# A hybrid decoder step: the denominators' Ln three activations later, and queries in 128-row tiles with the other head's rows zero

## The chip, the cores and the metric

The kernel runs on one Trainium2 chip, as one program on its 8 cores. Each core takes half of one of the four prompts (4096 tokens, after a halo of 2048) and 16 of the 128 decode samples; the cores exchange nothing. The metric is the device time in microseconds of the slowest core. A core has five engines with queues of their own: TensorE (PE, with its weight loads shown as PEld), VectorE (DVE), ScalarE (ACT), GpSimd (POOL) and SyncE (SP, which here only starts transfers). They meet at semaphores.

## The reference, cut to what matters

```python
def banded_attention(q, k, v, slopes, sinks, max_delta, dist):
    # blocks of 128 queries, each against 256 keys: its own block and the one before
    s = jnp.einsum("nbqgrd,nbkgd->nbgrqk", qb, kk).astype(jnp.float32) * (hd ** -0.5)
    p, lse = masked_softmax(s + bias, valid[:, None, None], sink)
    o = jnp.einsum("nbgrqk,nbkgd->nbqgrd", p.astype(v.dtype), vv)

def merge_branches(x, o_a_groups, lse_a, o_b, gates, w_branch_a, w_branch_b, w_out):
    wts = jax.nn.softmax(lse_a, axis=0)          # the three groups by their denominators
    o_a = jnp.einsum("gnth,gnthd->nthd", wts.astype(o_a_groups.dtype), o_a_groups)
    a = o_a.reshape(n, t, A_WIDTH) * jax.nn.silu(z_a)
    b = o_b.reshape(n, t, B_WIDTH) * jax.nn.silu(z_b)
```

A head has 64 channels. Mixer A has 8 heads in each of three groups, whose queries read every key, every 4th, or every 16th position; mixer B has 8 heads with 2 key heads and a sink added to each denominator. Queries and keys are RMS-normalised per head. The kernel computes exp(score/8) times a table of masks and ALiBi factors, without a maximum, and gets numerator and denominator from one matmul: beside 64 columns of values stand 64 columns of ones. The three groups of mixer A then need only be added before the division.

## The kernel before, in words

**Layout.** Activations stand transposed: 128 partitions hold the 64 channels of one head (rows 0 to 63, `H0`) and of the next (rows 64 to 127, `H1`). Four such pairs (c = 0 to 3) make 8 heads. A query tile `QR[i]` is 128 rows by 512 tokens, `q3T` 128 by 2048.

**Stages.** Up to 206 us the halo is normalised and projected. Stage A (206 to 1410 us) runs mixer A: for each pair c and each half of 2048 tokens, the units of the stride-16 group, then four windows of 512 tokens with the units of the other two groups. A unit is one projection of 512 tokens by 8 matmuls (L1141; values L1138 in 128-column pieces), then, for a query or key: Square on ScalarE (L1357), a matmul that sums squares (L1152), Ln and Exp on ScalarE (L1385, L1389), and the product on VectorE (L1535). Queries of the strided groups go by way of a tile `SQ` and are sorted by residue by a copy on GpSimd (L1792). Stage B (1410 to 1733 us) does mixer B in 8 windows, with small steps for the decode samples woven in. The rest gates, merges and multiplies by the output matrix, and runs the decode samples; the change does not touch it.

**A score tile** is 512 columns of scores: TensorE multiplies keys by queries (L1179), with 64 rows of both, those of the head; ScalarE takes the exponential (L1404), VectorE multiplies by the mask (L1575), TensorE multiplies by the values (L1199) into bank UA for the first head, UB for the second. A band tile has matmuls of 128, 256 and 128 columns, a strided tile four of 128. Stage A has 128 tiles of stride 16, 128 of stride 4 and 128 band tiles, stage B 128 band tiles.

**The end of a group** (`fin`). In stage A, VectorE adds bank and stride-16 part (L1582) for each head. At the second head ScalarE takes Ln of the denominators in two halves (L1416, L1417), which also brings each head's denominator to its numerator's rows, then Exp of its negative (L1421), and GpSimd multiplies with the gate (L1799) and the numerators (L1805, L1808). In stage B, VectorE copies the numerator's half from the bank (L1588), ScalarE reads the other half of the bank for Ln (L1429), and TensorE waits for both before it writes the bank again; GpSimd then multiplies (L1799, L1810).

**The order.** `make_order` writes one list that all engines follow, each taking its own steps, strictly in order. `spread` then moves the later steps of a chain on ScalarE (`rsq` is L1389, `silu2`, `silu3`, `finx` is L1421) behind the next step in which ScalarE has work; what is still due is flushed at the sixth matmul of a unit. `PS` has three banks for projections, three for scores and sums, two for UA and UB.

## Time and profile before

| | us |
|---|---|
| median of 3 runs | 2263.51 |
| lowest, highest | 2255.23, 2271.31 |
| profiled execution, its own time | 2244.81 |
| its span on the slowest core (core 3) | 2243.2 |
| spans of the 8 cores | 2224.5 to 2243.2 |

The profile is one execution, 1.6 us longer as a whole than its span and 18.7 us (0.8%) below the median of the runs shown. Busy times are sums over an engine, and ends of matmuls are modelled; what a tile costs TensorE is therefore read from one start to the next. PEclk is the granted clock as a share of 2.4 GHz; its two levels are 1.2 and 2.4 GHz, and a mean of 0.93 is a mixture of both.

### The profile page before, as it was taken

Reading aid. Unit: us, or ns where it says so; the run is one execution under the profiler, and the core shown is the slowest. Engines: PE = TensorE matmul, PEld = TensorE weight load, DVE = VectorE, ACT = ScalarE, POOL = GpSimd, SP = SyncE. Lnnn points to the kernel's source line nnn. Section 1 sums busy time; section 2 is a strip of 40 time slices with the busy share of each in tenths; the row PEclk is TensorE's granted clock in tenths of the full one; section 3 lists DMA queues with packets and bytes.
Section 4 is the critical chain, followed back from the end, with each engine's and each line's share of the span. In section 5 each row is a group of like instructions: output and inputs, shape, how many; then the busy total and the mean of one; then the engine's idle time right before and its main releaser. Section 6 shows DMA issues by size and latency. Waiting matters only on the chain.

```text
span 2243.2 us, 44235 instructions; the slowest of 8 cores (2224.5 to 2243.2 us)
## 1 busy us (share of the span) xinstructions
PE 1866.2 (83%) x14352; PEld 1059.9 (47%) x14352; DVE 1232.4 (55%) x1948; ACT 1187.6 (53%) x2190; POOL 432.6 (19%) x513
## 2 busy tenths in 40 slices
PE   3677676888899968988869898884887899999996
PEld 1454453554555536555445554442443445444443
DVE  3544355545455534555525556673774677667763
ACT  3544365667476745767637685785887111111110
POOL 1132102113112221121311212331223011111111
PEclk8798887999899988999979998897998999999998
DMA  7597766789857895659866688797455577666765
GB/s 177 146 219 202 143 160 136 150 171 184 183 163 154 177 200 140 172 144 207 160 151 172 167 173 188 155 167 161 141 169 135 162 212 226 203 211 200 198 181 150
DMA packets 133134, 387.66 MB, mean 173 GB/s; under 512 B 15392, under 2 KB 87600, under 8 KB 128656
## 3 DMA queue, kind: packets, MB, share of 16 engines
q10 hardware_dynamic: 5680, 178.06, 32.8%
q1 hardware_dynamic: 97024, 119.95, 19.8%
q0 software_dynamic: 30208, 86.82, 17.7%
q8 instruction: 124, 2.03, 0.4%
q14 instruction: 98, 0.80, 0.2%
HBM read 360.08 MB, written 230.06 MB: 263 GB/s over the span
## 4 chain that ended last, share of the span: by engine, by line
PE 60%; ACT 11%; issue 9%; DVE 8%; DMA 8%; ACTq 1%; another core or an unknown queue 1%; POOL 0%; DVEq 0%; SPq 0%; POOLq 0%
PE ps L1141 19%; PE ps L1252 9%; PE ps L1138 8%; PE ps L1199 6%; PE ps L1179 5%; PE ps L1271 5%; PE ps L1284 4%; PE ps L1152 2%; DMA rw<-win 2%; DMA sa<-ra 2%; ACT nl L1385 2%; DVE pt L1575 2%; DMA xT<-scr_x 2%; ACT expt L1404 2%; ACT sq L1357 1%
## 5 line engine op out<-in xcount | busy, mean ns | idle before, releaser
L1141 PE MATMUL ps<-xT,rw 128*128 128x512 bf16 x2368 | 629.3, 401 | 52.5 <-DMA xT<-scr_x 34.4
L1575 DVE TENSOR_TENSOR pt<-expt,mask 128x512 bf16<-128x512 f32 x512 | 379.1, 756 | 228.8 <-ACT expt L1404 207.7
L1141 PEld LDWEIGHTS ps<-xT,rw 128*128 128x128 bf16 x2368 | 235.7, 104 | 291.4 <-issue 100.0
L1404 ACT ACTIVATE expt<-ps 128x512 f32<-128x512 f32 x512 | 298.8, 602 | 94.2 <-PE ps L1179 87.0
L1357 ACT ACTIVATE sq<-ps 128x512 bf16<-128x512 f32 x257 | 151.4, 589 | 222.1 <-PE ps L1141 221.2
L1385 ACT ACTIVATE nl<-ps,epsS 128x512 f32<-128x512 f32 x257 | 175.8, 684 | 150.0 <-PE ps L1152 143.0
L1138 PE MATMUL ps<-rw,xT 128*128 128x128 bf16 x3328 | 224.0, 226 | 12.4 <-issue 11.0
L1138 PEld LDWEIGHTS ps<-rw,xT 128*128 128x128 bf16 x3328 | 212.7, 121 | 20.7 <-issue 14.5
L1199 PE MATMUL ps<-pt,rd 128*128 128x128 bf16 (+1 forms) x1280 | 186.7, 277 | 12.4 <-DVE pt L1575 6.5
L1792 POOL COPY ra<-sq 128x512 bf16<-128x512 bf16 x64 | 67.1, 1048 | 650.2 <-DVE sq L1535 575.7
L1179 PE MATMUL ps<-ra,rd 64*128 64x128 bf16 (+1 forms) x1280 | 157.1, 237 | 38.5 <-DVE ra L1614 25.8
L1152 PE MATMUL ps<-sq,bonesB 128*128 128x512 bf16 x257 | 99.0, 385 | 101.4 <-ACT sq L1357 98.2
L1389 ACT ACTIVATE nl<-nl 128x512 f32<-128x512 f32 x257 | 161.5, 628 | 7.7 <-ACT nl L1385 0.8
L1799 POOL TENSOR_TENSOR ld<-ld,ra 128x512 f32<-128x512 f32 x64 | 76.0, 1187 | 458.0 <-ACT ld L1421 429.0
L1252 PE MATMUL ps<-xT,rc 128*128 128x512 bf16 x640 | 151.8, 384 | 10.0 <-DVE ra L1566 5.5
L1476 ACT ACTIVATE rw<-rw 128x8 f32<-128x8 f32 x64 | 13.3, 208 | 261.1 <-DVE rw L1676 261.1
L1179 PEld LDWEIGHTS ps<-ra,rd 64*128 64x128 bf16 x1280 | 77.2, 104 | 150.6 <-issue 138.1
L1199 PEld LDWEIGHTS ps<-pt,rd 128*128 128x128 bf16 x1280 | 101.0, 109 | 71.5 <-issue 56.2
L1271 PE MATMUL ps<-rw,rb 128*128 128x512 bf16 x512 | 122.6, 383 | 6.0 <-DVE rd L1636 6.0
L1284 PE MATMUL ps<-ra,rd 128*128 128x512 bf16 x512 | 121.4, 382 | 4.5 <-DVE ld L1641 3.8
L1535 DVE SCALAR_TENSOR_TENSOR rd<-ps,qkgS,nl 128x512 bf16<-128x512 f32 (+2 forms) x90 | 65.1, 723 | 97.1 <-ACT nl L1389 96.2
L1535 DVE SCALAR_TENSOR_TENSOR sq<-ps,qkgS,nl 128x512 bf16<-128x512 f32 x64 | 48.1, 751 | 121.9 <-ACT nl L1389 121.8
(172 smaller groups left out, 2500.2 us busy)
## 6 DMA issues: line engine op xcount, KB each, us to landing
xT<-scr_x SPq DMA_DIRECT2D x40, 1024.0 KB, 10.5
sa<-ca ACTq DMA_DIRECT2D x32, 1020.0 KB, 8.9
ra<-ca POOLq DMA_DIRECT2D x48, 512.0 KB, 6.4
rw<-win POOLq DMA_DIRECT2D x72, 256.0 KB, 13.9
rb<-x SPq DMA_DIRECT2D x32, 512.0 KB, 6.1
rb<-xh SPq DMA_DIRECT2D x16, 512.0 KB, 7.5
scr_x<-xT POOLq DMA_DIRECT2D x8, 1024.0 KB, 9.3
scr_ab<-ra SPq DMA_DIRECT2D x64, 128.0 KB, 5.3
```

The costliest lines, as they stand in the source:

```text
L1138: ins = pe.matmul(bank[:, 128 * i:128 * i + 128], lhsT=x_of(u)[:, k, off:off + step * 127 + 1:step], rhs=wt[:, k, :], start=(k == 0), stop ...
L1141: ins = pe.matmul(bank[:, 0:u.ncols], lhsT=wt[:, n, :], rhs=rhs, start=(n == 0), stop=(n == 7))
L1179: ins = pe.matmul(PS[3 + u.st][:, c0:c0 + w], lhsT=kap[rows, :], rhs=qap[rows, :], start=True, stop=True)
L1199: ins = pe.matmul(o(ub), lhsT=vap[:, 0:128] if u.h == 0 else vap[:, 64:192], rhs=PT[u.t % 4][:, c0:c0 + w], start=u.first and i == 0, stop ...
L1252: ins = pe.matmul(PS[u.bank][:, :], lhsT=WG[u.j][:, n, :], rhs=xT[:, n, 512 * u.w:512 * u.w + 512], start=(n == 0), stop=(n == 7))
L1271: ins = pe.matmul(PS[4 + half][:, :], lhsT=(WPA, WPB)[half][:, k, 128 * u.j:128 * u.j + 128], rhs=AB[u.gw % 2][:, 4 * half + k, :], start= ...
L1284: ins = pe.matmul(PS[UA if u.half == 0 else UB][:, :], lhsT=MIX[u.gw % 2][:, n, 128 * u.b:128 * u.b + 128], rhs=WOUT[:, n, 512 * u.half:51 ...
L1357: act.activation(out=SQ[u.si][:, 0:u.ncols], in_=PS[u.bank][:, 0:u.ncols], func=AF.Square).then_inc(s_sq, 1)
L1385: act.activation(out=nl[:, 0:u.ncols], in_=PS[3 + u.st][:, 0:u.ncols], func=AF.Ln, bias=epsS[:, 0:1], scale=1.0).then_inc(s_ln, 1)
L1389: act.activation(out=nl[:, 0:u.ncols], in_=nl[:, 0:u.ncols], func=AF.Exp, scale=-0.5).then_inc(s_rn, 1)
L1404: act.activation(out=EXPT[u.t % 3][:, :], in_=PS[3 + u.st][:, :], func=AF.Exp, scale=0.125).then_inc(s_exp, 1)
L1575: dve.tensor_tensor(out=PT[u.t % 4][:, :].rearrange("p (a c) -> p a c", c=256), in0=EXPT[u.t % 3][:, :].rearrange("p (a c) -> p a c", c=25 ...
```

## The change

Queries are kept in twice as many columns: `QR[i]` is now 128 by 2 by 512. Part 0 holds the first head's queries in rows 0 to 63 and zeros in rows 64 to 127, part 1 the second head's with zeros above. The score matmul takes all 128 rows of keys and queries; the other head's keys meet zeros. The zeros are written once, by four memsets on VectorE ahead of the first strided query. VectorE writes a plain query in two halves of 64 rows, GpSimd sorts a strided one in two. Columns and number of matmuls stay.

The Ln of denominators becomes a step of its own, `finl`, that `spread` puts behind the third following step in which ScalarE has work, and no longer flushes at a unit's sixth matmul; Exp (`finx`) follows one such step later. It is pulled forward only ahead of a gate that needs its buffer, or when a second group ends. Stage B takes the same form as stage A: VectorE copies the whole bank, Ln reads that copy for both heads, TensorE waits for the copy alone, and GpSimd multiplies in two halves. `BKF`, `BKO` and `BVO` move into space shared with `q3T`, and so wait for the last score of stage A.

```diff
-    RA = Region("ra", 32 * 1024)
+    RA = Region("ra", 42 * 1024)
     xTh = RA.carve([128, 8, SBT], BF16)
     RA.reset()
     O3 = RA.many(2, [128, SBT], F32)
-    q3T = RA.carve([128, SBT], BF16)
-    QR = RA.many(6, [128, 512], BF16)
+    q3T = RA.carve([128, 2, SBT], BF16)
+    QRA = RA.carve([128, 12, 512], BF16)
+    QR = [QRA[:, 2 * i:2 * i + 2, :] for i in range(6)]
...
+    BKF, BKO, BVO = CT[1][:, 0:512], CT[1][:, 512:640], CT[1][:, 640:768]
...
-                uq1 = norm_unit((k, CH_Q(1, c)), xfill[w], "x", 0, [(ALL, QR[q1])], q_tile=qr_tile[q1])
-                uq2 = norm_unit((k, CH_Q(2, c)), xfill[w], "x", 2, qdst=QR[q2].rearrange("p (r i) -> p r i", r=4), step=4, q_tile=qr_tile[q2])
+                uq1 = norm_unit((k, CH_Q(1, c)), xfill[w], "x", 0, [(H0, QR[q1][H0, 0, :]), (H1, QR[q1][H1, 1, :])], q_tile=qr_tile[q1])
+                uq2 = norm_unit((k, CH_Q(2, c)), xfill[w], "x", 2, qdst=QR[q2].rearrange("p h (r i) -> p h r i", r=4), step=4, q_tile=qr_tile[q2])
...
-        return what in ("score", "kout") or (what == "fin" and (u.kind != "A" or u.h == 1))
+        return what in ("score", "kout") or (what == "fin" and u.kind == "ev3")
 
     def spread(steps):
 
         out, due = [], []
-
-        def advance():
-            what, u = due.pop(0)
+        after = {"silu2": "silu3", "finl": "finx"}
+
+        def advance(i):
+            what, u, k = due.pop(i)
             out.append((what, u, 0))
-            if what == "silu2":
-                due.append(("silu3", u))
+            if what in after:
+                due.append([after[what], u, 1])
 
         for step in steps:
             what, u, n = step
-            if (what == "mm" and n == 5) or (what == "post" and u.kind not in ("norm", "silu")) or what in ("kout", "piece", "send"):
+            if what in ("piece", "send") or (what == "post" and u.kind in ("fload", "abl", "sstart", "merge")):
                 while due:
-                    advance()
+                    advance(0)
+            elif (what == "mm" and n == 5) or (what == "post" and u.kind not in ("norm", "silu")) or what == "kout":
+                while any(d[0] not in ("finl", "finx") for d in due):
+                    advance(next(i for i, d in enumerate(due) if d[0] not in ("finl", "finx")))
+            fins = [d[1] for d in due if d[0] in ("finl", "finx")]
+            must = u.sz_fin if what == "post" and u.kind == "silu" else fins[0] if what == "fin" and len(fins) > 1 else None
+            while any(d[1] is must for d in due):
+                advance(next(i for i, d in enumerate(due) if d[1] is must))
             out.append(step)
-            if has_act(what, u) and due:
-                advance()
+            if has_act(what, u):
+                for d in due:
+                    d[2] -= 1
+                ready = [i for i, d in enumerate(due) if d[2] <= 0]
+                if ready:
+                    advance(ready[0])
             if what == "norm":
-                due.append(("rsq", u))
+                due.append(["rsq", u, 1])
             elif what == "post" and u.kind == "silu":
-                due.append(("silu2", u))
+                due.append(["silu2", u, 1])
             elif what == "fin" and u.kind in ("A", "B") and u.h == 1:
-                due.append(("finx", u))
+                due.append(["finl", u, 3])
         while due:
-            advance()
+            advance(0)
...
-                rows = H0 if u.h == 0 else H1
+                q.wait_ge(s_qzero, 4)
                 for ks, kap, qap, c0, w in u.s:
-                    ins = pe.matmul(PS[3 + u.st][:, c0:c0 + w], lhsT=kap[rows, :], rhs=qap[rows, :], start=True, stop=True)
+                    ins = pe.matmul(PS[3 + u.st][:, c0:c0 + w], lhsT=kap, rhs=qap, start=True, stop=True)
...
-                        if old.kind == "B":
-                            q.wait_ge(s_ldl, old.ln + 1)
...
-            elif what == "fin" and u.kind == "A" and u.h == 1:
+            elif what == "finl":
                 ld, t0, t1 = LD[u.li], TT[u.other.ti], TT[u.ti]
                 q.wait_ge(s_tta, u.q + 1)
-                if u.ai_old is not None:
-                    q.wait_ge(s_asm, grp(u.ai_old).f + 1)
-                act.activation(out=ld[H0, :], in_=t0[H1, :], func=AF.Ln).then_inc(s_ldl, 1)
-                act.activation(out=ld[H1, :], in_=t1[H0, :], func=AF.Ln).then_inc(s_ldl, 1)
+                if u.li_old is not None:
+                    q.wait_ge(s_asm, grp(u.li_old).f + 1)
+                if u.kind == "A":
+                    act.activation(out=ld[H0, :], in_=t0[H1, :], func=AF.Ln).then_inc(s_ldl, 1)
+                    act.activation(out=ld[H1, :], in_=t1[H0, :], func=AF.Ln).then_inc(s_ldl, 1)
+                else:
+                    q.wait_ge(s_skx, 2)
+                    act.activation(out=ld[H0, :], in_=t0[H1, :], func=AF.Ln, bias=skW[H1, u.c:u.c + 1]).then_inc(s_ldl, 1)
+                    act.activation(out=ld[H1, :], in_=t1[H0, :], func=AF.Ln, bias=skW[H0, u.c:u.c + 1]).then_inc(s_ldl, 1)
             elif what == "finx":
                 ld = LD[u.li]
-                q.wait_ge(s_ldl, u.ln + (2 if u.kind == "A" else 1))
+                q.wait_ge(s_ldl, u.ln + 2)
                 act.activation(out=ld[:, :], in_=ld[:, :], func=AF.Exp, scale=-1.0).then_inc(s_ldx, 1)
-            elif what == "fin" and u.kind == "B":
-                ld = LD[u.li]
-                ub, R, X = (UA, H0, H1) if u.h == 0 else (UB, H1, H0)
-                q.wait_ge(s_pv, u.t + 1)
-                q.wait_ge(s_skx, 2)
-                if u.li_old is not None:
-                    q.wait_ge(s_asm, grp(u.li_old).f + 1)
-                act.activation(out=ld[R, :], in_=PS[ub][X, :], func=AF.Ln, bias=skW[X, u.c:u.c + 1]).then_inc(s_ldl, 1)
...
+                if u is first_q:
+                    q.wait_ge(s_proj, last_halo + 1)
+                    for i, R in ((0, H1), (1, H0)):
+                        dve.memset(q3T[R, i, :], 0.0).then_inc(s_qzero, 1)
+                        dve.memset(QRA[R, i:12:2, :], 0.0).then_inc(s_qzero, 1)
...
-                dve.tensor_copy(out=TT[u.ti][R, :], in_=PS[ub][R, :]).then_inc(s_tta, 1)
+                dve.tensor_copy(out=TT[u.ti][:, :], in_=PS[UA if u.h == 0 else UB][:, :]).then_inc(s_tta, 1)
...
-                    pool.tensor_copy(out=u.qdst, in_=SQ[u.si][:, :].rearrange("p (i r) -> p r i", r=u.step)).then_inc(s_qre, 1)
+                    qsrc = SQ[u.si][:, :].rearrange("p (i r) -> p r i", r=u.step)
+                    pool.tensor_copy(out=u.qdst[H0, 0], in_=qsrc[H0]).then_inc(s_qr0, 1)
+                    q.wait_ge(s_qr0, u.r + 1)
+                    pool.tensor_copy(out=u.qdst[H1, 1], in_=qsrc[H1]).then_inc(s_qre, 1)
...
-                if u.kind == "A":
-                    pool.tensor_tensor(out=a[H0, :], in0=TT[u.other.ti][H0, :], in1=ld[H0, :], op=ALU.mult).then_inc(s_as0, 1)
-                    n_as0 += 1
-                    q.wait_ge(s_as0, n_as0)
-                    pool.tensor_tensor(out=a[H1, :], in0=TT[u.ti][H1, :], in1=ld[H1, :], op=ALU.mult).then_inc(s_asm, 1)
-                else:
-                    pool.tensor_tensor(out=a[:, :], in0=TT[u.ti][:, :], in1=ld[:, :], op=ALU.mult).then_inc(s_asm, 1)
+                pool.tensor_tensor(out=a[H0, :], in0=TT[u.other.ti][H0, :], in1=ld[H0, :], op=ALU.mult).then_inc(s_as0, 1)
+                n_as0 += 1
+                q.wait_ge(s_as0, n_as0)
+                pool.tensor_tensor(out=a[H1, :], in0=TT[u.ti][H1, :], in1=ld[H1, :], op=ALU.mult).then_inc(s_asm, 1)
...
+                q.wait_ge(d_bo[0], 16)
+                q.wait_ge(d_bo[1], 16)
```

TensorE's own order is the same before and after. ScalarE's moves. In stage A, at the group's end of the window that is finished near 511 us, it was (`sq`, `nl`: the norm's tiles; `expt`: exponentials of scores; `ld`: the denominators; `rb`: copies for outputs; `sa` from `ca`: a transfer that ScalarE starts):

```order
L1404 ACTIVATE expt<-ps 128x512 x2
L1416 ACTIVATE ld<-tt 64x512
L1417 ACTIVATE ld<-tt 64x512
L1421 ACTIVATE ld<-ld 128x512
L1385 ACTIVATE nl<-ps,epsS 128x512
L1357 ACTIVATE sq<-ps 128x512
L1389 ACTIVATE nl<-nl 128x512
L1404 ACTIVATE expt<-ps 128x512
```

and is now:

```order
L1405 ACTIVATE expt<-ps 128x512 x2
L1386 ACTIVATE nl<-ps,epsS 128x512
L1357 ACTIVATE sq<-ps 128x512
L1390 ACTIVATE nl<-nl 128x512
L1405 ACTIVATE expt<-ps 128x512
L1386 ACTIVATE nl<-ps,epsS 128x512
L1390 ACTIVATE nl<-nl 128x512
L1366 ACTIVATE rb<-ps 128x512
L1418 ACTIVATE ld<-tt 64x512
L1419 ACTIVATE ld<-tt 64x512
L1400 ACTIVATE rb<-ps 128x128
L1427 ACTIVATE ld<-ld 128x512
```

The two Ln and the Exp stand seven activations later, and the next unit's Square comes right behind one Ln of the norm.

In stage B, a group in the later half of the stage, ScalarE's order was:

```order
L1404 ACTIVATE expt<-ps 128x512
L1375 ACTIVATE nl<-nl,oneS 128x512
L1429 ACTIVATE ld<-ps,skW 64x512
L1379 ACTIVATE nl<-nl 128x512
L1357 ACTIVATE sq<-ps 128x512
L1404 ACTIVATE expt<-ps 128x512 x2
L1429 ACTIVATE ld<-ps,skW 64x512
L1421 ACTIVATE ld<-ld 128x512
L1385 ACTIVATE nl<-ps,epsS 128x512
```

and is now:

```order
L1405 ACTIVATE expt<-ps 128x512
L1376 ACTIVATE nl<-nl,oneS 128x512
L1380 ACTIVATE nl<-nl 128x512
L1357 ACTIVATE sq<-ps 128x512
L1405 ACTIVATE expt<-ps 128x512 x2
L1386 ACTIVATE nl<-ps,epsS 128x512
L1390 ACTIVATE nl<-nl 128x512
L1405 ACTIVATE expt<-ps 128x512 x2
L1357 ACTIVATE sq<-ps 128x512
L1422 ACTIVATE ld<-tt,skW 64x512
L1423 ACTIVATE ld<-tt,skW 64x512
```

The Ln that stood inside the group, one behind each head, stand together behind it.

VectorE at the first strided queries, now (`rc`: keys, `sq`: queries that GpSimd sorts); before, the same rows without the memsets:

```order
L1539 SCALAR_TENSOR_TENSOR rc<-ps,qkgS,nl 128x512
L1525 MEMSET ra 64x2048
L1526 MEMSET ra 64x6x512
L1525 MEMSET ra 64x2048
L1526 MEMSET ra 64x6x512
L1539 SCALAR_TENSOR_TENSOR sq<-ps,qkgS,nl 128x512
```

Four instructions are put ahead of the first strided query's product, and of all that VectorE does behind it.

## Rows read from the trace of the kernel before

**Rows 1.** The page's first line and part 1: busy time, share, instructions.
```profile
span 2243.2 us, 44235 instructions; the slowest of 8 cores (2224.5 to 2243.2 us)
PE 1866.2 (83%) x14352; PEld 1059.9 (47%) x14352; DVE 1232.4 (55%) x1948; ACT 1187.6 (53%) x2190; POOL 432.6 (19%) x513
```

**Rows 2.** Windows: stages A and B, then three of 50 us inside.
```profile
core 3: us, PE busy (x) PEld busy (x) DVE busy (x) ACT busy (x) POOL busy (x), PEclk, DMA share, GB/s
410.00:1410.00 1000.00, 867.58 (x7302) 530.22 (x7301) 506.18 (x751) 648.93 (x1144) 205.02 (x196) 0.93 0.75 170
1410.00:1733.00 323.00, 246.97 (x1670) 120.69 (x1669) 201.72 (x339) 251.10 (x438) 91.52 (x86) 0.90 0.66 156
606.00:656.00 50.00, 48.52 (x459) 31.07 (x458) 28.30 (x43) 39.90 (x69) 5.67 (x5) 1.00 0.69 183
1606.00:1656.00 50.00, 43.73 (x289) 20.79 (x287) 37.76 (x63) 45.58 (x81) 14.73 (x12) 1.00 0.58 173
306.00:356.00 50.00, 36.99 (x264) 21.84 (x264) 25.62 (x33) 29.32 (x58) 2.90 (x6) 0.80 0.40 116
```

**Rows 3.** Page part 4: the chain that ended last, by engine.
```profile
PE 60%; ACT 11%; issue 9%; DVE 8%; DMA 8%; ACTq 1%; another core or an unknown queue 1%; POOL 0%; DVEq 0%; SPq 0%; POOLq 0%
```

**Rows 4.** Timeline, TensorE (start us, us): a stride-16 tile, a band tile.
```profile
905.76 0.59 PE L1141 MATMUL ps<-xT,rw 128*128 128x512 bf16 x2
906.28 0.46 PE L1179 MATMUL ps<-ra,rc 64*128 64x128 bf16 x4
906.68 0.40 PE L1199 MATMUL ps<-pt,rc 128*128 128x128 bf16 x4
906.91 1.89 PE L1141 MATMUL ps<-xT,rw 128*128 128x512 bf16 x8
...
923.53 0.40 PE L1199 MATMUL ps<-pt,rd 128*128 128x256 bf16 x3
923.86 0.39 PE L1179 MATMUL ps<-ra,rd 64*128 64x128 bf16 x3
924.19 0.40 PE L1199 MATMUL ps<-pt,rd 128*128 128x256 bf16 x3
924.42 1.46 PE L1141 MATMUL ps<-xT,rw 128*128 128x512 bf16 x6
```

**Rows 5.** Timeline, TensorE: three score tiles in a row, both heads.
```profile
247.85 0.78 PE L1179 MATMUL ps<-ra,rc 64*128 64x128 bf16 x12
```

**Rows 6.** Page part 5: VectorE's mask multiplication, one per score tile.
```profile
L1575 DVE TENSOR_TENSOR pt<-expt,mask 128x512 bf16<-128x512 f32 x512 | 379.1, 756 | 228.8 <-ACT expt L1404 207.7
```

**Rows 7.** Waits of TensorE, stage A: us in total, times, longest.
```profile
PE ps L1152 <- ACT sq L1357: 45.7, 24, 2.7
PE ps L1141 <- DMA xT<-scr_x: 34.4, 3, 17.5
```

**Rows 8.** Waits of ScalarE, stage A, the row of the Ln.
```profile
ACT ld L1416 <- DVE tt L1582: 55.4, 30, 3.7
```

**Rows 9.** Timeline, one group's end in stage A; brackets are idle before.
```profile
511.21 0.63 ACT L1416 ACTIVATE ld<-tt 64x512 f32<-64x512 f32 x1 [1.73 <-DVE tt L1582]
514.53 0.38 PE L1152 MATMUL ps<-sq,bonesB 128*128 128x512 bf16 x1 [1.66 <-ACT sq L1357]
```

**Rows 10.** Waits of TensorE, stage B.
```profile
PE ps L1179 <- DVE ra L1614: 25.8, 2, 25.5
PE ps L1152 <- ACT sq L1357: 15.2, 12, 2.6
```

**Rows 11.** VectorE's groups, shapes apart: busy us, mean ns, idle before.
```profile
L1535 DVE SCALAR_TENSOR_TENSOR rd<-ps,qkgS,nl 64x512 bf16<-64x512 f32 x16 | 12.0, 750 | 8.4 <-ACT nl L1389 8.2
L1541 DVE COPY rd<-rd 64x512 bf16<-64x512 bf16 x8 | 2.3, 290 | 0.1
```

**Rows 12.** GpSimd's groups, same columns.
```profile
L1792 POOL COPY ra<-sq 128x512 bf16<-128x512 bf16 x64 | 67.1, 1048 | 650.2 <-DVE sq L1535 575.7 <-PE ps L1141 72.9 <-POOL ra L1808 0.6
L1805 POOL TENSOR_TENSOR ra<-tt,ld 64x512 bf16<-64x512 f32 x32 | 41.8, 1305 | 8.6 <-POOL ld L1799 8.6
```

41 lines of the change are left out of this document (15 added, 26 removed).

## The prediction, as put on record before the changed kernel had run

> **What bounds the kernel now.** I read the page first, then the chain of waits, the windows by stage, and the timeline around single score tiles. TensorE is busy 83% of the span, VectorE 55%, ScalarE 53% [rows 1], and 60% of the chain that ended last is TensorE's own work [rows 3]. Averages hide that the stages differ. In stage A, TensorE is busy 868 of 1000 us and ScalarE 649; in stage B, TensorE 247 of 323 and ScalarE 251 [rows 2]. In a dense stretch of A (606 to 656 us) it is 48.5 against 39.9 of 50: TensorE's to bound, with ScalarE close. In the dense stretch of B (1606 to 1656 us) ScalarE has 45.6 of 50 [rows 2]. So a shorter TensorE helps in A, and hardly in B.
>
> **What a score tile costs TensorE.** Starts of matmuls tell it. Values times probabilities, 128 rows and 512 columns in all, take from 906.68 to 906.91, which is 0.23 us. The stride-16 score tile before it, also 512 columns but 64 rows, takes from 906.28 to 906.68, 0.40 us; and it begins 0.52 us behind two matmuls of 512 columns (905.76), which at twice 0.22 (0.23 less the small border) are 0.44. So this tile loses 0.17 inside and at its end and 0.08 to 0.09 ahead of it, 0.26 in all [rows 4]. The band tile: 0.33 from the values before (923.53) to it (923.86), 0.33 from it to the next values (924.19), against 0.23 from there to 924.42: 0.10 and 0.10, together 0.20 [rows 4]. Borders between groups of 128 rows show no such loss; what is common to the four lossy borders is that 64 rows meet 128. The tile of stride 4 lies between, and I take 0.21.
>
> **The drain removed.** There are 512 tiles [rows 6]; the code makes 128 of stride 16, 128 of stride 4, and 128 band tiles in A, 128 in B. Stage A: 128 x 0.26 + 128 x 0.21 + 128 x 0.20 = 86 us; stage B: 128 x 0.20 = 26 us. With 128 rows everywhere each border should look like that at 906.91. What of it reaches the end: in A, TensorE still waits for a Square 45.7 us and for transfers 34.4 us [rows 7], and near such a wait a shorter matmul only waits longer; ScalarE has room (39.9 of 50 even in the dense stretch), but not in every microsecond. I take 0.8 of 86, **69 us**; bounds 40 and 86. In B ScalarE could give back at most 4.4 of each 50 us [rows 2], over the some 270 us that are dense 24 us, and an in-order engine is never filled. I take **8 us**; bounds 0 and 26. The 25.8 us that TensorE stands for VectorE's L1614 in B [rows 10] is a decode step that waits for a transfer, and stays.
>
> **Ln later, stage A.** ScalarE stood 55.4 us, 30 times, at L1416 for VectorE's addition [rows 8]. One case: 1.73 us idle, then Ln, and three more activations before the Square that TensorE needs, and TensorE stands 1.66 us at L1152 [rows 9]. All Squares together cost it 45.7 us in 24 waits [rows 7], nearly one for each group. Moved, Ln is passed by the Square, and the addition is done by the time it comes. Some of the 45.7 is ScalarE's plain backlog, so I take 0.7 of it, **33 us**; bounds 10, and 50 if the chain behind L1416 also shortens.
>
> **Ln later, stage B.** TensorE waits 15.2 us for Squares there [rows 10], ScalarE does the same number of activations, and nothing is added; what is won is in the 8 us above.
>
> **What is added.** (1) VectorE writes 64 plain queries (32 in A, 32 in B) in two instructions. 64 rows take 750 ns [rows 11], as 128 rows do, so 64 x 0.75 = 48 us more on an engine that is busy 506 of 1000 us in A and 202 of 323 in B [rows 2]. The hiding work is TensorE's next unit; without it each would cost 0.75. The copy of a whole bank instead of a half is as long, rows not counting. (2) GpSimd sorts 64 queries in two copies: 64 x 1.05 = 67 us more; and 32 times in B one more product, at 1.30 us 42 us [rows 12]. It is busy 433 of 2243 us [rows 1]. In front of a strided tile the second copy delays the queries by 1.05 us; plain tiles come first in a window and hide it. Behind a copy on GpSimd stand weight loads and the products of a group. For (1) and (2) together I take **5 us** on the path, a twentieth of 157; bounds 0 and 40. (3) Four memsets, 2 x (2048 + 3072) = 10240 elements per partition, 20 times the 512 of a copy of 290 ns [rows 11]: **6 us** ahead of VectorE's chain at 216 us, where TensorE waits for VectorE anyway; bounds 3, and 15 at the 0.75 us of a product for every 512. (4) Faster matmuls reach a tile of `xT` sooner, but the load takes as long: 3 waits of 34.4 us now [rows 7], and I add **7 us**, a fifth of them again; bounds 0 and 20. (5) `BKF` and its like wait for the last score of A, which lies one window behind: nothing; if the last score came late, one wait of a microsecond.
>
> **Sum.** 69 + 8 + 33 - 5 - 6 - 7 = 92 us. Against the profiled execution: 2244.8 - 92 = 2153 us. The median of the runs shown is 18.7 us above that execution, so I forecast **2171 us**. All bounds at their worst give 40 + 0 + 10 less 40, 15 and 20, a loss of 25 us; all at their best 86 + 26 + 50 less 3, a gain of 159. They will not fall together; a third of the way to either end gives 2150 to 2210 for this case, and as the largest term is bounded tightest I take 2145 to 2205.
>
> **A rule against the change.** Stage A begins with three tiles in a row, of which the third belongs to the other head; they take 0.78 us for 12 matmuls or 1536 columns [rows 5], where 3 x 0.23 is 0.69; nothing overlaps, the two halves of the rows never work side by side. The Trainium skill (TensorE: Matmul & The Clock Gate, section Packing small matmuls) says the opposite of what is done here: leave small contractions in separate row groups, as they then run at the same time. If that were at work here, half of 512 x 0.22 = 113 us of columns, 56 us, would be hidden now and lost by padding; the trace does not show it.
>
> **The rivals.** (a) ScalarE takes over in A as well. With A 100 us shorter, it would be busy 649 of 900 us, 72%, and in single stretches all of the time; VectorE's double writes stand in the same loop. Gain 45 us: 2218. For it: waits for Squares exist now. Against: 39.9 of 50. (b) More than summed: all 112 us of drain and the 45 of waits go, the clock follows, and costs stay hidden; gain 135: 2128. For it: the clock was 1.00 where TensorE was busiest (606 to 656 us) and 0.80 where it was busy 37.0 of 50 (306 to 356 us) [rows 2]. (c) It does not do what it says: the border loss comes not from rows but from a change of operands, and stays. Only Ln's 33 less 18 of costs: 2248. Against: the borders of the two 128-row groups in rows 4. (d) **Slower.** TensorE's clock falls: wherever TensorE stood before, the stretch behind it is at 1.2 GHz more often, and if matmuls that end sooner only leave longer stands for ScalarE, stages A and B could run at the 0.80 of 306 to 356 us instead of 0.92 [rows 2]. TensorE's 1115 busy us there would become 1115 x 0.92/0.80, 167 us more: 2263.5 - 92 + 167 = 2338. It decides from a mean of 0.85, where the gain is used up. Against: a stand costs more clock than a border, and stands should get fewer. (e) The two halves do overlap somewhere now, slower too: 56 us of hidden columns lost, and of the rest only Ln's 33 less 18: 2263.5 + 56 - 15 = 2304; rows 5 speak against.
>
> **How the numbers follow.** Forecast 0.62; (a) 0.17; (b) 0.09; (c) 0.05; (d) 0.05; (e) 0.02. A measurement of this kernel tells about 1%, 23 us, from no change. Faster by over 1% (below 2241): forecast, (a), (b), less a tail of 0.01: 0.87. Within 1%: (c) and that tail with part of (d) where the clock falls less: 0.08. Slower: 0.05. The range holds the forecast's own range, (a) and most of (b): 2128 to 2235.
>
> **What would show it.** Starts in the timeline: score tile to values 0.23 us, not 0.33 to 0.40, and 0.22 x 2 ahead of it. ScalarE's wait for `tt` near zero, TensorE's wait for Squares in A near 15 us. Stage A about 100 us shorter, B about 10, the rest unchanged at 510 us. Busy VectorE 48 to 55 us higher, GpSimd 109. Mean clock 0.92 or more. Wrong if the borders stay, if TensorE's wait for Squares grows past 45 us, or if B gets longer because queries come late.

## The result, and the profile after

The changed kernel takes 2286.31 us, the median of 3 runs (2285.14 to 2297.38), against 2263.51 before: 1.0119 times as long, with a 95% interval of 1.0081 to 1.0158. The forecast was 2171 (2128 to 2235), so it is 115 us out, and the sign is wrong.

The page's first line, two lines of its part 1 and the chain by engine, to set beside [rows 1, 3]:

```profile
span 2295.8 us, 44401 instructions; the slowest of 8 cores (2273.8 to 2295.8 us)
PE 1782.2 (78%) x14352; PEld 1089.3 (47%) x14352; DVE 1302.5 (57%) x2016; ACT 1181.4 (51%) x2188; POOL 537.3 (23%) x609
...
PE 48%; ACT 13%; DMA 12%; issue 12%; DVE 10%; another core or an unknown queue 2%; ACTq 1%; POOL 1%; SPq 1%; DVEq 0%; POOLq 0%
```

TensorE is busy 84 us less, as meant, and the kernel is still longer: TensorE's share of the chain fell from 60 to 48%, transfers' rose from 8 to 12%. The same windows as in [rows 2]:

```profile
core 3: us, PE busy (x) PEld busy (x) DVE busy (x) ACT busy (x) POOL busy (x), PEclk, DMA share, GB/s
410.00:1410.00 1000.00, 803.96 (x7476) 548.64 (x7474) 549.50 (x809) 656.55 (x1161) 266.12 (x261) 0.93 0.80 172
1410.00:1733.00 323.00, 219.04 (x1446) 124.88 (x1444) 206.84 (x324) 217.72 (x389) 112.68 (x96) 0.86 0.64 139
606.00:656.00 50.00, 47.70 (x487) 33.85 (x485) 30.88 (x46) 41.61 (x72) 5.39 (x7) 0.98 0.80 195
1606.00:1656.00 50.00, 36.72 (x243) 21.25 (x243) 35.13 (x54) 37.30 (x67) 18.64 (x15) 0.90 0.40 109
```

In stage A the same 1000 us hold 7476 matmuls instead of 7302, only 2% more, though TensorE was busy 64 us less for them. In stage B TensorE and ScalarE are busy a smaller share (219 and 218 of 323 us instead of 247 and 251), and the clock is 0.86 instead of 0.90.

The drain is gone, though. TensorE's timeline (start, us, then the instructions), a stride-16 tile between projections and values, and two band tiles:

```profile
897.33 0.59 PE L1144 MATMUL ps<-xT,rw 128*128 128x512 bf16 x2
897.76 0.41 PE L1182 MATMUL ps<-ra,rc 128*128 128x128 bf16 x4
898.00 0.39 PE L1200 MATMUL ps<-pt,rc 128*128 128x128 bf16 x4
...
902.85 0.38 PE L1182 MATMUL ps<-ra,rd 128*128 128x128 bf16 x3
903.07 0.39 PE L1200 MATMUL ps<-pt,rc 128*128 128x128 bf16 x4
903.29 0.38 PE L1182 MATMUL ps<-ra,rd 128*128 128x128 bf16 x3
903.51 0.39 PE L1200 MATMUL ps<-pt,rc 128*128 128x128 bf16 x4
```

Two projections take 0.43 to the tile, the stride-16 tile 0.24, the band tile 0.22; before they took 0.52, 0.40 and 0.33 [rows 4].

**Where the time stands.** The table is worked out from the records, on all 8 cores (median). Stage A begins with the first projection of a window and ends with the 384th Exp of scores, stage B with the 512th. Within a stage the time from each matmul's start to the next is split: its columns at 2.4 GHz; the same again where the granted clock was 1.2 GHz (cold); what is left, if it is over 150 ns, a wait; if less, a border.

| us | before | after | old form in B | before, no copies | after, no copies | old form in B, no copies |
|---|---|---|---|---|---|---|
| A: all | 1170 | 1169 | 1141 | 1117 | 1045 | 1043 |
| A: cold, waits, borders | 60, 202, 117 | 55, 269, 40 | 54, 251, 40 | 46, 154, 118 | 37, 167, 41 | 36, 168, 40 |
| B: all | 335 | 379 | 334 | 307 | 361 | 301 |
| B: cold, waits, borders | 15, 91, 26 | 40, 137, 2 | 13, 117, 2 | 14, 63, 27 | 38, 118, 2 | 11, 86, 2 |
| last stage | 518 | 531 | 516 | 509 | 520 | 510 |

(The last four columns are experiments, told below. In this table the last stage ends with the last matmul; where the text gives a last stage, it ends with the last instruction, 4 or 5 us later: 522 before, 536 after.) Borders fell by 77 us in A and 24 in B, 101 together. Everything else in the result is what took their place. The profiled execution of the changed kernel is the slowest of its three, 11 us above the median, and its stage A is on the long side: four experiments that have the same stage A, and differ from it only in B, show 1138, 1139, 1142 and 1144 us. So by those four A did gain, by 26 to 32 us; B lost 44 and the last stage 13.

Waits of TensorE after (us in total, times, longest) from 410 to 1410 us and then from 1410 to 1733, beside [rows 7, 10]:

```profile
PE ps L1144 <- DMA xT<-scr_x: 61.6, 5, 17.6
PE ps L1141 <- DMA rw<-win: 13.3, 2, 12.5
PE ps L1155 <- ACT sq L1357: 8.9, 17, 1.1
...
PE ps L1200 <- DVE tt L1591: 29.0, 16, 2.7
PE ps L1182 <- DVE ra L1617: 27.3, 2, 26.8
PE ps L1182 <- ACT expt L1405: 13.2, 13, 2.5
PE ps L1155 <- ACT sq L1357: 8.9, 3, 4.6
```

Squares cost 8.9 instead of 45.7, as meant; transfers of `xT` cost 61.6 instead of 34.4, and weights 13.3. In B a new row leads: values wait for VectorE's copy of the bank, 29.0 us. But this row is not what sets the changed kernel apart. The experiment with the old form in B, told below, shows it too over the same stretch:

```profile
PE ps L1212 <- DVE tt L1608: 23.8, 17, 1.7
```

Over this stretch it was 4.5 us before and is 23.9 with only the queries changed, so it came with the 128-row queries; that TensorE now reaches the bank sooner would explain it.

### The profile page after: what moved, and what is told of

It reads as the page before. It is cut to its first block, busy times and chain, and to the rows that moved or that the text cites. A ratio compares the mean times of both kernels' runs of the same rounds, so it can differ in the third digit from the quotient of the medians.

```text
span 2295.8 us, 44401 instructions; the slowest of 8 cores (2273.8 to 2295.8 us)
## 1 busy us (share of the span) xinstructions
PE 1782.2 (78%) x14352; PEld 1089.3 (47%) x14352; DVE 1302.5 (57%) x2016; ACT 1181.4 (51%) x2188; POOL 537.3 (23%) x609
## 4 chain that ended last, share of the span: by engine, by line
PE 48%; ACT 13%; DMA 12%; issue 12%; DVE 10%; another core or an unknown queue 2%; ACTq 1%; POOL 1%; SPq 1%; DVEq 0%; POOLq 0%
PE ps L1144 16%; PE ps L1253 8%; PE ps L1141 6%; PE ps L1272 4%; DMA rw<-win 4%; PE ps L1200 3%; PE ps L1284 3%; PE ps L1182 3%; DMA sa<-ra 2%; ACT expt L1405 2%; PE ps L1155 2%; DMA xT<-scr_x 2%; DVE pt L1579 2%; ACT nl L1386 2%
## 5 line engine op out<-in xcount | busy, mean ns | idle before, releaser
L1144 PE MATMUL ps<-xT,rw 128*128 128x512 bf16 x2368 | 642.9, 407 | 91.5 <-DMA xT<-scr_x 61.6
L1579 DVE TENSOR_TENSOR pt<-expt,mask 128x512 bf16<-128x512 f32 x512 | 397.4, 791 | 227.0 <-ACT expt L1405 218.0
L1386 ACT ACTIVATE nl<-ps,epsS 128x512 f32<-128x512 f32 x257 | 176.3, 686 | 224.3 <-PE ps L1155 222.2
L1141 PE MATMUL ps<-rw,xT 128*128 128x128 bf16 x3328 | 224.9, 227 | 40.5 <-DMA rw<-win 13.3
L1796 POOL COPY ra<-sq 64x512 bf16<-64x512 bf16 x64 | 65.5, 1024 | 631.7 <-DVE sq L1539 512.5
L1182 PE MATMUL ps<-ra,rd 128*128 128x128 bf16 (+1 forms) x1280 | 156.6, 240 | 54.7 <-DVE ra L1617 27.3
L1539 DVE SCALAR_TENSOR_TENSOR ra<-ps,qkgS,nl 64x512 bf16<-64x512 f32 (+1 forms) x129 | 96.6, 749 | 145.7 <-ACT nl L1390 134.1
L1390 ACT ACTIVATE nl<-nl 128x512 f32<-128x512 f32 x257 | 161.3, 628 | 7.7 <-ACT nl L1386 0.8
L1182 PEld LDWEIGHTS ps<-ra,rd 128*128 128x128 bf16 x1280 | 105.8, 109 | 112.2 <-issue 75.6
L1474 ACT ACTIVATE rw<-rw 128x8 f32<-128x8 f32 x64 | 13.3, 208 | 272.7 <-DVE rw L1679 272.7
L1200 PEld LDWEIGHTS ps<-pt,rd 128*128 128x128 bf16 x1280 | 116.7, 111 | 71.2 <-issue 62.2
## 6 DMA issues: line engine op xcount, KB each, us to landing
xT<-scr_x SPq DMA_DIRECT2D x40, 1024.0 KB, 15.2
```

The lines of the kernel that those rows point to most:

```text
L1141: ins = pe.matmul(bank[:, 128 * i:128 * i + 128], lhsT=x_of(u)[:, k, off:off + step * 127 + 1:step], rhs=wt[:, k, :], start=(k == 0), stop ...
L1144: ins = pe.matmul(bank[:, 0:u.ncols], lhsT=wt[:, n, :], rhs=rhs, start=(n == 0), stop=(n == 7))
L1182: ins = pe.matmul(PS[3 + u.st][:, c0:c0 + w], lhsT=kap, rhs=qap, start=True, stop=True)
L1200: ins = pe.matmul(o(ub), lhsT=vap[:, 0:128] if u.h == 0 else vap[:, 64:192], rhs=PT[u.t % 4][:, c0:c0 + w], start=u.first and i == 0, stop ...
L1386: act.activation(out=nl[:, 0:u.ncols], in_=PS[3 + u.st][:, 0:u.ncols], func=AF.Ln, bias=epsS[:, 0:1], scale=1.0).then_inc(s_ln, 1)
L1390: act.activation(out=nl[:, 0:u.ncols], in_=nl[:, 0:u.ncols], func=AF.Exp, scale=-0.5).then_inc(s_rn, 1)
```

## Theories and experiments

**T1:** in stage A transfers take the gain; the bulk copies of the decode caches, which ScalarE issues along the whole kernel (177, of them 123 in A), hold up the loads of `xT` and weights. **T2:** stage B's growth comes from the new form of a group's end there. Rivals: the doubled writes of queries, or the clock as a whole. Under T2 four mechanisms compete: the ring of four `tt`, GpSimd's second product (P), the place of Ln and Exp in ScalarE's order (O to O4), and Ln reading the copy instead of the bank (O5). In what follows a ratio is to the kernel before, run beside it on the same chip (medians 2247 to 2254 us), so 0.010 is 22.5 us; B is the stage's median over cores.

### The parts by themselves

Only the queries change:

```diff
-                    ins = pe.matmul(..., lhsT=kap[rows, :], rhs=qap[rows, :], ...)
+                    ins = pe.matmul(..., lhsT=kap, rhs=qap, ...)
```

> Only the queries change (128-row tiles, zeros, doubled writes); Ln stays where it was before and stage B keeps its old end of a group. Theory T2 (the new end of a group in stage B costs the 44 us by which B grew): B is 315 to 335 us here (before 334, changed kernel 378). Theory T1 (stage A is paced by something other than TensorE, most likely transfers): A stays within 10 us of 1170 although TensorE's starts show the drain gone; the whole is 2235 to 2265. Rival R1 (the doubled writes of queries are what slows the kernel): B is 365 or more, the whole 2280 or more. Rival R2 (the clock pays for it): the mean granted clock falls to 0.905 as in the changed kernel and A and B both lose.

Measured: 0.9891 (0.9851 to 0.9930), 25 us faster. A 1153, B 331, last stage 517. B did not grow: the doubled writes are not what slows it, and the clock is 0.921, not 0.905. R1 and R2 fall. But A gained only 17 us. T1 had said at most 10, and 2235 us or more for the whole, so it missed its own bounds here; what took the drain's gain in this kernel is read from the waits below.

Only Ln and the end of a group change (`finl` in the order, bank copied whole, two products):

> Only Ln and the end of a group change; queries stay in 64-row halves. T2: B is 370 to 390 us (as much as in the changed kernel or more, since the drain is still there), TensorE waits for the copy of a bank about 20 times in B, the whole is 2285 to 2310. R1: B stays at 330 to 340 and the whole at 2240 to 2265. For stage A, T1 says 1160 to 1175; the prediction's step (33 us for Ln later) would give about 1137.

Measured: 1.0221 (1.0161 to 1.0281). A 1167, B 373, last stage 534. The new form lengthens B by 39 us, and the last stage by 12, without any change of the queries. T2 holds.

The changed kernel with the old end of a group in B alone:

```diff
-                act.activation(out=ld[H0, :], in_=t0[H1, :], func=AF.Ln, bias=...)   # both heads, from tt, later
+                act.activation(out=ld[R, :], in_=PS[ub][X, :], func=AF.Ln, bias=...) # each head, from the bank, at its end
```

> The changed kernel with stage B's end of a group as before (Ln from the bank at once, half a bank copied, one product per group); queries 128 rows, Ln late in stage A only. T2: B is 310 to 335 us, the whole 2225 to 2245. R1: B stays at 365 or more, the whole 2275 or more. The end stage tells whether its 14 us more in the changed kernel belong to the end of a group (back to 522) or to the queries and the moved buffers (stays at 536).

Measured: 0.9816 (0.9780 to 0.9852), 2213.57 us, faster than both kernels and than the 2225 to 2245 expected. A 1142, B 333, last stage 521. Both the 44 us of B and the growth of the last stage belong to the end of a group.

Ln later in A alone:

> The kernel before with nothing but Ln three activations later in stage A; queries in 64-row halves and the old end of a group in B. The prediction's term was 33 us. From the difference of the kernel with the old form in B (0.982) and that with only the queries changed (0.989), 17 us. If the two changes share the gain, since one shortens TensorE and the other ScalarE's stands, it is less alone: 0 to 10 us, the whole 2240 to 2250. If the terms are independent, 12 to 22 us, the whole 2228 to 2238.

Measured: 0.9959 (0.9919 to 0.9998), 9 us. Behind 128-row queries the same edit is worth 0.9891 less 0.9816, 17 us. The intervals do not separate the two.

What the drain and the doubled writes are worth: 128-row queries prepared, but score matmuls of 64 rows; and each query written once, with 128-row matmuls.

> The kernel with only the queries changed, but its score matmuls again take the 64 rows of the head: zeros, doubled writes on VectorE and GpSimd and the larger buffers stay, the drain comes back. Against the kernel with only the queries changed (2227, ratio 0.989) it gives what the removed drain is worth, against the kernel before what the doubled writes cost. The prediction's terms: the drain 77 us, the doubled writes 5 and the memsets 6, so 2262 to 2270 here and 2185 for the other. If transfers take the gain in stage A, the drain is worth 30 to 50 us here and the writes cost 5 to 15: 2255 to 2275. If the doubled writes are what eats the gain, this kernel is at 2290 or more.

> The kernel with only the queries changed, but each query is written once, 128 rows into the first part; the second part stays zero, so the second head's scores are left out of the computation and its outputs are not the reference's. Score matmuls take 128 rows. It is the drain removed with no doubled writes. If the doubled writes cost little on the path (the prediction said 5 us), it is 0 to 15 us faster than with them: 2212 to 2227. If they eat the gain, it is 30 us or more faster: under 2197.

Measured: 1.0023 (0.9990 to 1.0057) and 0.9824 (0.9748 to 0.9899). By the first kernel the doubled writes, sorts and memsets cost 5 us (between -2 and 13); by the second, which keeps the memsets, writes and sorts alone cost 15, with an interval from -4 to 34. The drain is worth 1.0023 less 0.9891, 30 us (18 to 42 by the two intervals), of 101 us of borders that went.

### Where stage A's gain went

Both kernels without the bulk copies (the expectation calls them 123; that is stage A's share, all 177 are left out):

```diff
-                act.dma_start(out=RCOPY[u][1], in_=RCOPY[u][0]).then_inc(d_bulk, 16)
```

> The kernel before without the 123 bulk copies of the decode caches (they are left out, so the cache outputs are not the reference's). It sets the ground for the same edit of the changed kernel. Theory T1 (transfers pace stage A): A falls from 1170 to 1120 or less, waits for xT from 34 us to under 10. Rival to T1 (the engines in lockstep pace it): A within 20 us of 1170.

> The changed kernel without the bulk copies, again with the cache outputs left out. T1: A is now 60 us or more shorter than in the kernel before without bulk copies, since the transfers that took the gain are gone; TensorE waits under 15 us for xT. Rival to T1: A is only 10 to 35 us shorter than there, as with the bulk copies, and TensorE waits in many places for VectorE and ScalarE instead. B is 35 to 50 us longer than there in both theories.

Measured: 0.9552 (0.9524 to 0.9580) and 0.9513 (0.9489 to 0.9536). Now A is 1117 before and 1045 after, 72 us shorter: with borders 77 us less, only 13 us more of waits stand against it, where with copies there were 49 to 67. TensorE's wait for `xT` is gone from both. Landing times show why; the transfers of stage A (size, median us from issue to landing), first before and after as they are, then both without copies:

```profile
xT<-scr_x SPq DMA_DIRECT2D x27, 1024.0 KB, 11.3
rw<-win POOLq DMA_DIRECT2D x43, 256.0 KB, 20.0
```

```profile
xT<-scr_x SPq DMA_DIRECT2D x28, 1024.0 KB, 15.2
rw<-win POOLq DMA_DIRECT2D x43, 256.0 KB, 22.3
```

```profile
xT<-scr_x SPq DMA_DIRECT2D x28, 1024.0 KB, 5.8
rw<-win POOLq DMA_DIRECT2D x43, 256.0 KB, 5.5
```

```profile
xT<-scr_x SPq DMA_DIRECT2D x30, 1024.0 KB, 6.2
rw<-win POOLq DMA_DIRECT2D x43, 256.0 KB, 6.1
```

A megabyte of `xT` lands in 5.8 us alone and in 11.3 beside the copies; after the change, with the same copies in less of TensorE's time, in 15.2. T1 holds for the two edits together. What the copies cost is 101 us before (2250 less 2149); it rises to 135 with the old form in B (0.9816 less 0.9216, the second measured next).

Leaving out the copies also spares ScalarE their issue, some 0.52 us each. That is not what is gained: TensorE's waits for ScalarE in A are as long without them. The waits of TensorE in A by what ended them (us in total, medians over the 8 cores, worked out from the records):

| | ScalarE | VectorE | `xT` and weights |
|---|---|---|---|
| before | 65 | 60 | 29 |
| 64-row score matmuls, doubled writes | 67 | 70 | 25 |
| only the queries | 89 | 77 | 33 |
| only Ln later in A | 30 | 71 | 57 |
| old form in B | 40 | 102 | 64 |
| changed kernel | 40 | 103 | 75 |
| before, no copies | 65 | 60 | 0 |
| old form in B, no copies | 41 | 99 | 0 |

So the drain's gain, by itself, went mostly into waits for ScalarE (67 to 89), and less into transfers (25 to 33). Ln later took 49 us of waits for ScalarE away behind it (89 to 40), and there transfers (33 to 64) and VectorE (77 to 102) took most of that. On its own, Ln later shortened the waits for ScalarE by 35 us, and waits for transfers grew by 28. Neither edit by itself was run without the copies.

The same with the old form in B:

> The kernel with the old end of a group in stage B, without the bulk copies (all 177 are left out, so the cache outputs are not the reference's). Against the kernel before without bulk copies (2148.5, ratio 0.955). If the terms add up as read so far, A is 1045, B 300 to 308, the last stage 514: the whole 2070 to 2085, 64 to 78 us less than the kernel before without copies, of which the prediction's drain and Ln in stage A were 102 less 18. If B's form was not independent of the copies, B stays above 320 and the whole above 2095.

Measured: 0.9216 (0.9180 to 0.9253), 2070.56 us: A 1043, B 300, last stage 514. Against the kernel before without copies that is 0.0336, 76 us less; with copies the same two edits are worth 41. The prediction's drain and Ln in A less what is added, 102 less 18, is 84; A is 74 us shorter here (1117 less 1043), where with the copies it is 28. Where transfers stand aside, its sum for A is 10 us off.

Do the copies cost by their place or by their number? First fewer beside the reloads of `xT`, more elsewhere in A:

```diff
+                    u.copyw = (1.8, 1.8, 0.4, 0.0)[w]     # windows; stride-16 units of keys and queries: 0.0
```

> The kernel with the old end of a group in stage B (2213.6, ratio 0.982), and the bulk copies placed otherwise in stage A: as many as before within 10, but none beside the units that follow or precede a reload of the x windows (stride-16 units and the fourth window of 512 tokens; few in the third), and more in the first two windows. T1 with its place (the copies cost where four megabytes of x are reloaded at once): the long bursts of A (142 to 146 us) fall to 130 or less, the waits for xT from 38 us to under 15, A by 25 to 50 us, the whole to 2165 to 2195. Rival (the copies cost by their number, wherever they stand, through weights and small transfers): A within 10 us of 1141, the whole within 15 of 2213.

Measured: 0.9857 (0.9758 to 0.9956); A 1147. A is eight bursts of 48 score tiles, one for each pair c and half of the tokens. The three long ones behind the first fell from 141 to 146 us to 124 to 127, the first rose from 221 to 228, and the short ones from 121 to 124 to 131 to 141: what one gains the other pays. `xT` no longer stands among the first waits, but weights do (29.9 us in 3 waits). The place as T1 had it is not it. That leaves the rival, number, which holds for A; its whole is 2 us outside what it said, as B and the last stage grew by 12 and 10. It is not clean either: by the trace this kernel has 115 copies in A instead of 123, and A is 6 us longer. Then fewer copies in A, by a larger weight of the last stage: 97 at 0.75, and 114 at 0.4.

```diff
-... copyw=0.25     # units of the last stage
+... copyw=0.75     # in the other kernel 0.4
```

> The kernel with the old end of a group in stage B, with the bulk copies shared out otherwise: about 96 instead of 123 in stage A, 57 instead of 24 in the last stage. By the two runs without copies and those with them, a copy in stage A costs about 97/123 = 0.8 us; in the last stage 24 copies cost 5 to 10 us, 0.2 to 0.4 each. T1 by number: A falls by 20 us to about 1120, the last stage grows by 7 to 13, the whole is 2195 to 2210. Rival (the last stage is as full of transfers as A: its writes and x loads get late): the last stage grows by 25 or more, the whole is 2213 or more.

> The kernel with the old end of a group in stage B (ratio 0.982), with some ten bulk copies moved from stage A to the last stage. With 27 fewer copies A was 53 us shorter (2.0 us each), and the last stage, with 33 more, 99 us longer. If A's price is even (2.0 us each) and the last stage's is low at first, A falls by 18 us, the last stage grows by 5 to 12, the whole is 2200 to 2210. If the last stage pays 3 us each from the first on, it grows by 33 and the whole is 2225 or more.

Measured: 1.0009 (0.9985 to 1.0034) with A 1088, B 322, last stage 620; and 0.9773 (0.9734 to 0.9812), 2193.88 us, with A 1110, B 331, last stage 533. So 26 copies fewer shorten A by 53 us and 33 more lengthen the last stage by 99; 9 fewer shorten A by 31 and 11 more lengthen the last stage by 12. My price of 0.2 to 0.4 us for a copy in the last stage was an average taken for a margin. These stage times are of one execution each, and A with one and the same code ranged from 1138 to 1170 us, so the 31 us for 9 copies are weak evidence. The last kernel has the lowest time of those that leave nothing out, 2.3% below the kernel before; against the old form in B with its copies as they were, 0.0043 or 10 us, the intervals do not separate it.

### What lengthens stage B

Six buffers `tt` instead of four, in the kernel with only Ln late:

> As the kernel with only Ln late, with six buffers tt instead of four, so that in B the copies of a group may run three groups deep instead of two. T2a (the ring of tt is what makes TensorE wait for the copy in B): B is 30 us or more shorter than with four buffers, the whole 2250 to 2270. T2b (the ring is not it, the steps come late in the order of ScalarE and VectorE): B within 8 us of the kernel with four buffers, the whole 2280 to 2305.

Measured: 1.0174 (1.0115 to 1.0233), B 372 against 373. The ring is not it.

One product of GpSimd instead of two:

> The changed kernel, but in stage B GpSimd makes one product of 128 rows per group instead of two of 64 rows; it reads one buffer tt for both heads, so the first head's numerators in B are left out and its outputs there are not the reference's. Everything else is as in the changed kernel. Theory P (the second product costs: beside a product of GpSimd, VectorE's mask product takes 0.95 to 1.65 us instead of 0.68, and tt is held longer): B goes from 378 to 335 to 350 us, the mask product in B from 804 to about 740 ns, the whole to 2240 to 2255. Theory O (the place of Ln and Exp in ScalarE's order, and TensorE waiting for the copy, cost): B stays at 365 or more, the whole at 2270 to 2290.

Measured: 1.0095 (1.0066 to 1.0124), B 377. The mask product became shorter (mean in B 748 ns instead of 804), B did not. P falls.

Ln one activation later instead of three:

> The changed kernel, but in stage B the two Ln come one activation after the group's end instead of three; the products of GpSimd stay split. Theory P: B stays within 10 us of 378, the whole at 2275 to 2295. Theory O, in the form that the delay of three is what makes the queries late: B falls below 360, the whole to 2250 to 2268. A third outcome, B longer than 385, would say that ScalarE now stands for the copy of the bank, as it stood for the addition in stage A before.

Measured: 1.0167 (1.0134 to 1.0200), B 386. It is the third outcome by 1 us, and the interval overlaps the changed kernel's; but its reason shows in the trace. from 1400 to 1700 us ScalarE's Ln waits 41.9 us for VectorE's copy, 16 times, where in the changed kernel it is 16.6 us, 7 times.

What the block looks like, in the timeline of the changed kernel (start us, duration us; brackets: idle before, and what ended it):

```profile
1639.62 0.69 ACT L1386 ACTIVATE nl<-ps,epsS 128x512 f32<-128x512 f32 x1 [1.95 <-PE ps L1155]
...
1640.50 0.72 ACT L1422 ACTIVATE ld<-tt,skW 64x512 f32<-64x512 f32 x1 [0.20 <-issue]
...
1641.24 0.72 ACT L1423 ACTIVATE ld<-tt,skW 64x512 f32<-64x512 f32 x1
1642.06 0.63 ACT L1427 ACTIVATE ld<-ld 128x512 f32<-128x512 f32 x1
...
1642.59 0.58 ACT L1372 ACTIVATE nl<-ps 128x512 f32<-128x512 f32 x1
...
1643.07 0.62 ACT L1390 ACTIVATE nl<-nl 128x512 f32<-128x512 f32 x1
...
1643.86 1.51 DVE L1539 SCALAR_TENSOR_TENSOR ra<-ps,qkgS,nl 64x512 bf16<-64x512 f32 x2 [3.19 <-ACT nl L1390]
...
1646.21 0.69 DVE L1591 COPY tt<-ps 128x512 f32<-128x512 f32 x1
...
1647.15 0.58 PE L1200 MATMUL ps<-pt,rd 128*128 128x256 bf16 x3 [2.45 <-DVE tt L1591]
```

Between a norm's Ln (L1386) and its Exp (L1390) stand both Ln and the Exp of a group, because `spread` pulls them forward ahead of the gate (L1372). The query's product on VectorE waits 3.19 us for that Exp, the copy of the bank comes behind it, and TensorE stands 2.45 us. ScalarE's order shows 19 of the 38 norms of B so, and none before (1 with the old form in B). The next run moves only the norm's Exp ahead of the block.

```diff
+            if must is not None and must.kind == "B" and any(d[1] is must for d in due):
+                while any(d[0] not in ("finl", "finx") for d in due):
+                    advance(next(i for i, d in enumerate(due) if d[0] not in ("finl", "finx")))
```

> The changed kernel with one rule more in the order of ScalarE in stage B: where the two Ln and the Exp of a group's end are pulled forward ahead of a gate, a norm's Exp that is pending goes ahead of them. The order shows 19 of 38 norms in stage B with four activations between their Ln and their Exp in the changed kernel, at most one in the kernel before; here one is left. Theory O2 (these three more activations, 2.07 us each time, make queries and scores late): 19 x 2.07 = 39 us; B falls from 378 to 335 to 350, the whole to 2240 to 2260. Rival O3 (it is not that Exp, but ScalarE's block itself or the wait of TensorE for the copy of a bank): B stays at 365 or more, the whole at 2270 or more.

Measured: 1.0072 (1.0051 to 1.0094), B 369. Stands of TensorE above 2 us in B fell from 22 to 12.5 (medians over cores), cold time from 40 to 30 us, waits stayed at 137. It is 8 us of the 44, the right direction, and a fifth of what O2 promised. The rival O3 has B right (365 or more), but the whole, 2262, is below its 2270.

Then ScalarE's whole order as before, and the rest of the new form kept:

```diff
-                act.activation(out=ld[R, :], in_=PS[ub][X, :], func=AF.Ln, bias=...)
+                act.activation(out=ld[R, :], in_=TT[u.ti][X, :], func=AF.Ln, bias=...)   # waits for VectorE's copy
```

> The changed kernel, but ScalarE's order in stage B is that of the kernel before: each head's Ln at that head's end of a group, Exp one activation later. All the rest of the new form stays: VectorE copies whole banks, Ln reads the copy, TensorE waits for the copy alone, GpSimd makes two products. Theory O4 (the block of Ln, Ln, Exp makes TensorE stand over 2 us again and again, and its clock falls behind each such stand): B is 330 to 345, stands above 2 us in B fall from 22 to about 8, the falls of the clock from 19 to 7 or 8, the whole is 2210 to 2230. Rival O5 (Ln from the copy instead of the bank makes ScalarE wait): B stays at 360 or more, the whole at 2250 or more.

Measured: 1.0363 (1.0327 to 1.0398), B 444, the longest of all; 32 stands above 2 us, cold time 58. O4 falls. ScalarE's waits between 1400 and 1700 us, first the kernel with the old form, then this one:

```profile
ACT expt L1418 <- PE ps L1192: 28.1, 1, 28.1
ACT nl L1399 <- PE ps L1165: 15.7, 16, 3.4
```

```profile
ACT ld L1438 <- DVE tt L1602: 114.4, 44, 5.8
```

and the changed kernel's row for the same time:

```profile
ACT ld L1422 <- DVE tt L1591: 16.6, 7, 5.3
```

The first two kernels have one and the same order on ScalarE. They differ in that Ln waits for VectorE's copy, in two buffers `tt` instead of one for a group, and in two products instead of one; the ring and the second product had no effect on B where each was tried above. The copy itself is no longer (686 ns for the whole bank, 685 for the half). It waits in VectorE's own queue behind query and mask products that wait for ScalarE's Exp: 44 waits of Ln, 114 us. Read from the bank, Ln waited for TensorE alone, 0.6 us. So the step that hurts is the new dependence. The later Ln stands, the less it waits for the copy: with no delay 114 us and B 444, with one activation 42 and 386, with three 16.6 and 378. Three activations of delay hide most of the wait and bring the block instead.

## Why the prediction was wrong, point by point

- **Cost of a border: right.** 101 us of borders went, against 86 + 26 = 112. The rivals that nothing would be saved (c) and that halves overlapped (e, and the rule of the Trainium skill weighed there) fall with it: 128-row tiles cost 0.22 to 0.24 us, and the same kernel with 64-row score matmuls was 30 us slower, not faster.
- **"What of it reaches the end", 69 and 8 us: failed.** The drain was worth 30 us. In A the step took 0.8 of the gain because waits for transfers and Squares were small before. By itself, the gain went mostly to waits for ScalarE, so rival (a) was real in part; the step also should have asked what the same transfers do in less time. The DMA share of stage A, 0.75 [rows 2], was read and not used. Without the bulk copies A is 72 us shorter. In B nothing of the 24 us of borders arrived with either kernel that keeps the old form (331 and 333 us against 334): waits grew by as much.
- **Transfers exposed again, 7 us: a term that was mis-sized.** Over all of A `xT` and weights cost TensorE 29 us before, 64 with the old form in B and 75 after (medians over the cores; 44.5, 63 and 78 on the slowest ones). The premise that "the load takes as long" failed too: 11.3 us became 15.2. With both edits of value the copies take 76 less 41, 35 us of the gain.
- **Ln later in A, 33 us: mechanism right, size off.** ScalarE's wait for the addition is gone and Squares cost 8.9 us where 15 was foretold. The waits for ScalarE fell by 35 us, as the term said, but transfers took 28 of them: the edit is worth 9 alone and 17 with the queries.
- **"Stage B: nothing is added": failed, and this turned the sign.** The new form there costs 1.0119 less 0.9816, 68 us (56 to 80): 44 in B and most of the rest in the last stage. The count of activations was the same, as said. What was not asked is whose result each now waits for, and where in the order it is flushed.
- **Doubled writes, sorts and memsets, 11 us: right**, 5 (-2 to 13), though one step of the working is not: a twentieth of 157 is 8, not 5. The memsets take 8.8 us (1.77, 2.62, twice each), not 6; VectorE is 70 us busier and GpSimd 105.
- **Rival (d), the clock: real, but in B alone.** Cold time in B rose from 15 to 40 us, over half of the growth; the mean over the kernel went from 0.925 to 0.91, not to the 0.85 at which (d) decides. In A cold time did not rise (60 and 55 us).
- **Sum by the runs:** +5 for what is added, -30 for the drain, -17 for Ln in A, +68 for B's form: +26 us, against 27 measured. These are steps from one kernel to the next, from the kernel before to the changed one, so they add up by construction, but for rounding. In another order the shares differ, as Ln's 9 and 17 show.

What stays open: how B's 44 us divide between the wait for the copy and the block. Each remedy alone failed; that each brings the other back fits the waits of ScalarE above, but no run takes away both and keeps the new form. By the table the growth over the old form in B is 27 us of cold time and 20 of waits. Why the last stage grows with B's form was not tried; its trace shows where: in its first 60 us TensorE stands 8 us with the old form and 20 after (medians), mostly for ScalarE's tile `nl`.

## What to carry to other kernels

Before spending a gain of one engine, ask which engine it waits for next, and what runs beside it at a fixed amount: at a DMA share of 0.75 a shorter TensorE met later transfers, and nearly half of the gain was gone. A step that is said to cost nothing because the same instructions run has to be checked for its releasers: from bank to copy, Ln came to depend on an engine that depends on ScalarE. And where several such edits come as one, run each by itself; here two were worth 41 us and the third cost 68.
